# Attention with heads in pairs: value products of two heads issued in turns to the two partition halves

## The diff under test

Units are ordered in pairs of heads: both heads of a pair with stream 0, then both with stream 1. O is issued once for two units, at every second step, ahead of PT of that step: its matmuls go in turns to head `h - 1` (partitions 0 to 63 of one bank) and head `h` (partitions 64 to 127 of the next bank). T of a head is issued two heads ahead. The two VectorE copies of O follow each other. The sum of a modulation chunk that stood behind O of unit (0, 0) now stands behind that of (1, 0).

```diff
-"four1", 1, 1): 8, ("O", 0, 0): 9}
+"four1", 1, 1): 8, ("O", 1, 0): 9}
...
 def attention_units(l):
-    return [(h, s) for h in range(H) for s in range(ACTIVE[l] // 2)]
+    return [(h, s) for h0 in range(0, H, 2) for s in range(ACTIVE[l] // 2) for h in (h0, h0 + 1)]
...
 def attention_steps(l):
     units = attention_units(l)
-    steps = [("T", 0)]
+    last = ACTIVE[l] // 2 - 1
+    steps = [("T", units.index((0, 0)))]
     for u in range(len(units) + 2):
         if u < len(units):
             steps.append(("S", u))
-        if u + 1 < len(units) and units[u + 1][1] == 0:
-            steps.append(("T", u + 1))
+            h, s = units[u]
+            if u == 0:
+                steps.append(("T", units.index((1, 0))))
+            if s == last and h + 2 < H:
+                steps.append(("T", units.index((h + 2, 0))))
+        if u >= 3 and u % 2:
+            steps.append(("O", u - 2))
         if 1 <= u <= len(units):
             steps.append(("PT", u - 1))
-        if u >= 2:
-            steps.append(("O", u - 2))
     return steps
...
             elif kind == "O":
+                add("dve", "O", h - 1, s)
                 add("dve", "O", h, s)
...
                     else:
-                        dst = group(l, "O", h, s)
+                        dst = [group(l, "O", h - 1, s), group(l, "O", h, s)]
                         for t in range(2):
                             wait_emptied(pe, l, "PT", h, s, t)
-                        half = slice(VD * (h % 2), VD * (h % 2) + VD)
-                        chain(dst[half, 0:SEQ], [(vtok[:, (NTILE - nk) + k, h, :], probsT[:, u % 2, k, :]) for k in range(nk)])\
-                            .then_inc(psum_full, 1)
+                        for k in range(nk):
+                            for i in range(2):
+                                ins = nc.tensor.matmul(dst[i][VD * i:VD * i + VD, 0:SEQ], vtok[:, (NTILE - nk) + k, h - 1 + i, :],
+                                                       probsT[:, i, k, :], start=k == 0, stop=k == nk - 1, skip_group_check=True)
+                                if k == nk - 1:
+                                    ins.then_inc(psum_full, 1)
...
-                        wait_full(dve, l, "O", h, s)
-                        half = slice(VD * (h % 2), VD * (h % 2) + VD)
-                        V.tensor_copy(oT[half, h // 2, SEQ * s:SEQ * s + SEQ], bank(l, "O", h, s)[half, 0:SEQ]).then_inc(emptied["dve"], 1)
+                        for h_ in (h - 1, h):
+                            wait_full(dve, l, "O", h_, s)
+                            half = slice(VD * (h_ % 2), VD * (h_ % 2) + VD)
+                            V.tensor_copy(oT[half, h // 2, SEQ * s:SEQ * s + SEQ], bank(l, "O", h_, s)[half, 0:SEQ]).then_inc(emptied["dve"], 1)
```

More of the change, by code:

```diff
@@ L41 @@
 EARLY = [4, 5, 10, 11, 6, 7, 8, 9]
-SUM_AFTER = {("q", 1): 4, ("q", 3): 5, ("c", 0): 10, ("u", 0): 11, ("cqT", 2): 6, ("kvup", 3, 1): 7, ("four1", 1, 1): 8, ("O", 0, 0): 9}
+SUM_AFTER = {("q", 1): 4, ("q", 3): 5, ("c", 0): 10, ("u", 0): 11, ("cqT", 2): 6, ("kvup", 3, 1): 7, ("four1", 1, 1): 8, ("O", 1, 0): 9}
 PIECE_AFTER = {("b", 0): (10, 0), ("b", 2): (10, 1), ("c", 0): (11, 0), ("c", 2): (11, 1), ("f", 0): (6, 0), ("f", 2): (6, 1)}
```

## The program it belongs to

```python
N_HEADS = 8; QK_NOPE = 64; QK_ROPE = 32; V_DIM = 64; QK_DIM = 96   # SEQ = CTX_LEN = 256, DEPTH = 2
def attention(q, k, v):
    ...
    def one_block(qblk):
        s = jnp.einsum("bqhd,bkhd->bhqk", qblk, k).astype(jnp.float32) * scale
        p = jax.nn.softmax(s, axis=-1)
        return jnp.einsum("bhqk,bkhv->bqhv", p.astype(v.dtype), v)
...
    yx = mix_stream(px, k_all, v_all, rope, prm)     # latent queries, 512 keys
...
    if ctx_out:                                      # layer 0 only
        yc = mix_stream(pc, kc, vc, None, prm)       # context queries, 256 keys
```

## Baseline

| | |
|---|---|
| median of 3 runs | 1689.38 us (1687.91 to 1691.26) |
| profiled execution | 1688.29 us, span 1686.4 us, mean granted TensorE clock 0.963 |
| TensorE busy (matmul) | 1526.3 us, 91% of the span |
| TensorE weight loads | 1064.8 us, 63% |
| VectorE busy | 919.8 us, 55% |
| ScalarE busy | 599.8 us, 36% |
| GpSimd busy | 352.8 us, 21% |
| chain that ended last | PE 69%, DMA 14%, DVE 11% of the span |

### Profiler output for the unedited kernel

One profiled execution on the slowest core, in us unless ns is written; L12 is line 12 of the kernel. 1 busy time (PEld: TensorE's weight loads), 2 busy tenths in 40 slices (PEclk: granted clock), 3 DMA queues, 4 the chain that ended last, 5 costly groups with the idle time before them and its releaser, 6 DMA issues.

```text
span 1686.4 us, 22672 instructions
## 1 busy us (share of the span) xinstructions
PE 1526.3 (91%) x7546; PEld 1064.8 (63%) x7546; DVE 919.8 (55%) x1579; ACT 599.8 (36%) x1034; POOL 352.8 (21%) x495
## 2 busy tenths in 40 slices
PE   5999999999988988999999987999999898888876
PEld 3677566677756755767767645866799664444442
DVE  1576778777885464777777734446656521110112
ACT  2332234423323433655656514334455511111111
POOL 3000000001112002465556520000011024333320
PEclk8999999999999989999999999999999999998998
DMA  9743340255566063899999973302255679999993
GB/s 334 255 155 123 125 150 1 76 200 189 185 239 230 31 252 128 294 369 359 364 371 367 354 249 119 124 29 100 88 188 191 252 264 414 415 414 415 416 372 138
DMA packets 122998, 393.88 MB, mean 234 GB/s; under 512 B 15556, under 2 KB 20116, under 8 KB 103472
## 3 DMA queue, kind: packets, MB, share of 16 engines
q1 hardware_dynamic: 104128, 359.42, 56.5%
q0 software_dynamic: 17440, 30.31, 5.2%
q10 hardware_dynamic: 1360, 3.23, 0.5%
HBM read 389.65 MB, written 30.50 MB: 249 GB/s over the span
## 4 chain that ended last, share of the span: by engine, by line
PE 69%; DMA 14%; DVE 11%; issue 2%; SPq 2%; ACT 1%; POOL 0%; POOLq 0%; DVEq 0%; ACTq 0%
PE ps L1212 14%; DMA ring<-in_w_up_e 10%; PE ps L1569 6%; PE ps L1547 3%; PE ps L1409 3%; PE ps L1532 3%; PE ps L1534 3%; PE ps L1533 3%; PE ps L1410 3%; PE ps L1411 3%; PE ps L1380 2%; DVE Grow L1712 2%; PE ps L1308 2%; PE ps L1309 2%; PE ps L1310 2%
## 5 line engine op out<-in xcount | busy, mean ns | idle before, releaser
L1547 PE MATMUL ps<-ring,oT_b 128*64 128x256 f32 x1152 | 154.2, 428 | 44.8 <-DMA ring<-in_w_up_e 44.2
L2073 DVE TENSOR_TENSOR ring_lo<-ring,m_lo 128x1024 fp32r<-128x1024 f32 x128 | 156.1, 1223 | 13.4 <-ACT m_lo L1094 4.0
L1547 PEld LDWEIGHTS ps<-ring,oT_b 128*64 128x64 f32 x1152 | 93.7, 153 | 96.9 <-DMA ring<-in_w_up_e 39.3
L1094 ACT ACTIVATE m_lo<-ring 128x1024 fp32r<-128x1024 f32 x128 | 135.5, 1061 | 42.3 <-PE ps L1534 31.9
L1409 PE MATMUL ps<-ring_lo,w_hi 128*128 128x512 f32 (+1 forms) x384 | 131.8, 343 | 3.9 <-DVE ring_lo L1899 3.7
L1712 DVE SCALAR_TENSOR_TENSOR Grow<-ring,small,Grow 128x512 f32<-128x512 f32 x182 | 131.1, 749 | 3.8
L2105 DVE TENSOR_TENSOR head<-ps,head 128x128 f32<-128x128 f32 (+1 forms) x68 | 23.9, 351 | 197.5 <-ACT head L1121 197.5
L1410 PE MATMUL ps<-h_lo,w_hi 128*128 128x512 f32 (+1 forms) x384 | 130.1, 339 | 0.0
L793 POOL TENSOR_TENSOR qkv<-qkv,head 128x512 f32<-128x512 f32 (+1 forms) x32 | 36.1, 1127 | 432.4 <-DVE head L1931 432.4
L838 POOL DMA_INDIRECT y_rows<-bT,small x68 | 99.3, 1460 | 27.2 <-issue 27.2
L1532 PE MATMUL ps<-m_lo,oT_lo 128*128 128x512 f32 x256 | 103.3, 404 | 0.0
(11 more groups left out here) (324 smaller groups left out, 3317.1 us busy)
## 6 DMA issues: line engine op xcount, KB each, us to landing
ring<-in_w_gate_e SPq DMA_DIRECT2D x68, 1024.0 KB, 9.5
ring<-in_w_up_e SPq DMA_DIRECT2D x68, 1024.0 KB, 13.8
ring<-in_w_ada SPq DMA_DIRECT2D x34, 1024.0 KB, 5.4
qkv<-in_w_down_e SPq DMA_DIRECT2D x34, 1024.0 KB, 14.6
ring<-in_w_in SPq DMA_DIRECT2D x13, 2048.0 KB, 10.1
cT<-in_w_down_e SPq DMA_DIRECT2D x17, 1024.0 KB, 9.4
fT<-in_w_down_e SPq DMA_DIRECT2D x17, 1024.0 KB, 11.0
qkv<-in_w_in SPq DMA_DIRECT2D x7, 2048.0 KB, 11.4
```

The source lines that it names most:

```text
L1094: nc.scalar.activation(pair(e_hi, j), pair(gu[u], j), ACT.Copy).then_inc(e_hi_ready, 1)
L1547: ins = nc.tensor.matmul(ps[64 * f:64 * f + 64, o:o + 256], xk, w, start=k == 0, stop=k == KC - 1, skip_group_check=True)
L2073: V.tensor_tensor(pair(gu_lo[u], j), pair(gu[u], j), pair(e_hi, j).bitcast(f32), ALU.subtract).then_inc(e_lo_ready, 1)
```

## Forecast, written ahead of the run

TensorE was taken to set the pace in attention, with VectorE second. Of nearly 19 us of TensorE time (7.6 in layer 1, 11.2 in layer 0) two thirds, 13 us, were counted: 1689.4 - 13 = 1676 us, range 1669 to 1684.

## Measured

Change in run time: -0.89%.

The changed kernel takes 1674.59 us (median of 6 runs, 1672.44 to 1681.96) against 1690.42 us (median of 6, 1687.91 to 1691.72): a ratio of 0.9911, 95% interval 0.9895 to 0.9927, or 15.8 us less. The profiled execution took 1672.44 us, its span is 1670.7 us and its mean granted clock 0.962 (0.963 before).

A forecast was written before the change was run, and what follows sets the result against it.

The forecast's parts named there:

- the main mechanism: Attention: value products of two heads, issued in turns to the two halves of the partitions, can stream at the same time.
- nearly 19 us of TensorE time: Value products in attention: 8 x 0.95 = 7.6 us saved in layer 1, 8 x 1.4 = 11.2 us in layer 0.
- two thirds: Attention of both layers: the share of nearly 19 us of TensorE time counted as collected, 13 us.
- the loss on VectorE in both layers: Attention: TensorE and VectorE become nearly equal, 4.36 and 4.08 us per unit, 6.98 and 6.58 per head; each waits.
- VectorE time of 6.58 us per head: Attention of layer 0: VectorE's busy time per head, 53.36/68 x 8.38, against 6.98 us that TensorE would need.
- every term but the products equal: Attention: the change keeps every matmul and copy; only the value products of two heads are issued in turns.
- the gain reaches the end: After attention in both layers: transfers nearly idle and TensorE work follows, so 1689.4 - 13 = 1676 us.
- The way to the other side: Attention: burst delays products and transposes behind softmax; TensorE waits 1.5 us more than saved per pair, 12 pairs; about 1707 us; slower 0.04.

## Review

### Why the prediction was right, and where it was wrong

The forecast was 13 us less, 1676 us in a range of 1669 to 1684; measured was 15.8 us less, 1674.59. The direction and the main mechanism were right, but the sum left out a term, and another was too large.

**The main cause is that the products of two heads run side by side in the two halves of the partitions.** With everything else kept, the turns and the two banks too, and both heads' products sent to one half, sixteen matmul instructions of a pair of heads took 3.64 us in place of 1.95 and eight took 1.91 in place of 1.08; the time rose from 1674.59 to 1684.29 us, 9.7 of the 15.8. The two attentions together went from 107.75 us to 118.97 (leaving out 1.68 us at a lower clock), 11.2 us. The Trainium skill, TensorEngine Tiling (Array Packing), section Tiling Modes, says that different tiles of the array can execute weight loads and matmuls in parallel; the trace agrees, with 3.64 / 1.95 = 1.87 times the rate. The expert matmuls of layer 1 in the trace before, 32 in 3.67 us, were the right evidence for it, since they had the same shape and alternated in the same way.

**The size of that term was somewhat off.** Forecast were nearly 19 us of TensorE time; it is 8 x 1.69 + 4 x 0.83 = 16.8 us, over eight pairs with sixteen instructions and four with eight. The estimate divided the length of a group by its instructions, which spreads the tail of the last matmul over all; eight followed by eight take 3.64 us, not 2 x 1.94. It also counted the last two heads of layer 1 in full, though their products, one half after the other, took 2.86 us in place of 3.64 already before.

**That two thirds would be collected held on average, by a guess, and not by the same path in both layers.** Of the 16.8 us, 11.2 arrived: 5.9 of 10.1 in layer 0 and 5.3 of 6.8 in layer 1. The share of two thirds was not worked out, so that it came out is luck. The forecast put the loss on VectorE in both layers. In layer 0 that was so: products became 1.69 + 0.83 = 2.52 us shorter per pair of heads, the pair only 1.27 us (15.59 to 14.32), with VectorE busy 13.64 of 14.32 us. With the copies of the products moved from VectorE to ScalarE the pair took 12.91 us. The forecast's VectorE time of 6.58 us per head there was low, since it came from a window with the emptying pipeline in it and from a step of 8.38 us that alternates with one of 8.13; two heads of the steady part had 14.05 of 16.51 us before. In layer 1 it was not so: the pair became 1.72 us shorter (10.25 to 8.53), all that the products gave, TensorE was busy all of the 8.53 us, and moving the copies changed nothing (8.52). What is missing there is missing at the end of the attention, where the pipeline empties: from its second pair of heads to the gates 3.6 of 5.1 us arrived. The Trainium skill, TensorEngine Tiling (Array Packing), section Performance Considerations, warns that after a fourfold speedup of TensorE the PSUM copy may become the bottleneck and advises both ScalarE and VectorE for it; layer 0 agrees already at 1.87 times the rate (14.32 to 12.91 us), layer 1 doesn't.

**The step that failed: the new order of the steps counted for nothing in the sum, and it is worth 3.5 to 6 us.** The forecast kept every term but the products equal. With the new order kept and both heads' products in one half, the kernel took 1684.29 us against 1690.55 for the kernel before in the same series (ratio 0.9966, 0.9951 to 0.9982), and its attentions 118.97 us against 122.44, both without their time at the lower clock. TensorE's idle time in the attentions was as before (12.45 us, 12.26 before), but its busy time was some 3.7 us shorter: groups of matmuls cost less in the new sequence. In the steady part of layer 1, where TensorE never waits, a pair of heads took 10.25 us in place of 10.63, and scores that follow transposes took 1.72 us where those that follow products took 1.82. The earlier transposes of keys and queries, put alone into the kernel before, gave about as much (1685.32 us against 1691.17, ratio 0.9970, 0.9956 to 0.9985) by another way: TensorE waited less for the copy of the transposed keys, 3.5 us on its weight-load side and 2.1 on its matmul side where it was 8.0 and 4.7 before. In the changed kernel these waits are 4.4 and 3.5 us. How much of its gain the earlier transposes give there stays open. The forecast asked only how long the products were, and so saw neither.

In the windows of attention the parts add up: 11.2 us from the products, 3.5 from the order and 1.05 that the trace before lost at the lower clock are the 15.7 us measured. Two thirds of 19 was about 2 us too much for the products, and nothing for the order was too little; that the two errors partly cancel is luck too.

**That the gain reaches the end was right for this kernel.** The stretch between the attentions took 836.18 us (836.50 before), the rest 487.71 (488.45). It is not a law: with the two heads' products issued one after the other, attention was 11.4 us shorter than before, yet the time only about 5 us lower, since the stretch between took 840 to 844 us. An estimated 2.7 us of that lie in the gates, which began at half the granted clock in both traces; the rest has no cause here. Why the clock fell there and not in the changed kernel, whose TensorE waited just as long before the gates (2.28 us; 2.27 there), stays open.

**The way to the other side**, a burst of products that delays the transposes behind softmax so that TensorE waits 1.5 us more per pair than it saves, was there in small: in the steady part of layer 0 TensorE idles 1.03 us per pair of heads (14.32 less 13.29) against 0.35 before, 0.23 to 0.53 us of it ahead of each group of products, while the pair became 2.19 us shorter.

### What to carry to other kernels

If two independent matmul chains each fill only half of the output partitions, issue them in turns to the two halves; here, merely placing chains of eight next to each other gave 0.81 us per pair, and turns gave 1.69. Before sizing such a gain, look at the second engine's busy time over one steady period, without the ends of the stretch, and at what else the reordering moves: here the order alone was worth 3.5 to 6 of the 15.8 us, and transposes issued earlier gave the kernel before about as much without any pairing. Judge a change in one stage by that stage's windows as well as by the time, since what happens behind it can hide several microseconds, here 4 to 8, of which an estimated 2.7 were the granted clock at the gates.

### What was not expected of the hardware

Two neighbouring chains to different halves overlapped by nearly the same time, 0.82 and 0.81 us, whether they were four or eight matmuls long: eight matmuls (two chains of four) took 1.09 us one chain after the other and 1.08 in turns, sixteen took 2.83 in chains and 1.95 in turns. At (3.64 - 1.91) / 8 = 0.22 us each, 0.81 us is about four matmuls. It is as if only matmuls within about four places of each other in the order of issue overlapped, but no run varied that distance, so this is not shown.

Small changes of the order also moved where TensorE runs at the lower of its two clocks (0.51 granted, 1.2 GHz, against 1.00, 2.4 GHz): the gates of layer 0 began at 1.00 in the kernels before and after, with products in one half and with the earlier transposes alone, at 0.51 and 0.52 in both traces with chains one after the other, and at 0.72 with the copies on ScalarE (all over the first 6 us), each after a wait of 1.87 to 3.69 us of TensorE. The length of that wait alone does not tell them apart: 2.28 us came before 1.00 and 2.27 before 0.51.
